# Rounded score products, reordered transfers and later sample steps in the attention loop of a decoder layer

## The edit

The order of the gate slices, the caches and the output weights on the queue is changed, the stage ring has three buffers for four, and the sample steps are spread over one sample a turn and put later: their VectorE start from turn 5 to 28, their products from turns 8 to 11 to turns 32 to 39, from 27 to 30 to turns 55 to 62, the other steps likewise. Scores were one float32 product with 64 partitions of contraction. They become two products of rounded operands over 128 partitions: the query's high part stands on one half of the partitions and its low part on the other, the key's high part (copied by ScalarE) is in both halves, and a second product takes the key's low part (VectorE). ScalarE makes the high part of the query in each turn, GpSimd the low part. The reduction writes into the ring of probabilities and the exponential works in place. The squares of tile 0 and the square root of the norm move from ahead of the loop into turns 2 to 9. The softplus of the step sizes moves two tiles later in the projection. The diff, cut to its core (the layout of some tiles, the semaphores' names, the softplus and the turn numbers of the smaller sample steps are left out):

```diff
+NSTG = 3
 ALPHA = 2.0 ** 0.25
 LN_EPS = 1e-5
 RMS_EPS = 1e-5
...
         gwh, gwl = (cut(RW + 4096 * i, KC, 512, whole=rounded) for i in range(2))
-        stage = [cut(RX + 6400 + 512 * i, 512) for i in range(4)]
+        stage = [cut(RX + 6400 + 512 * i, 512) for i in range(NSTG)]
         nrow = YA[:, 0, :]
 
         AW = P + NMETA + P
         A0 = R1 + 4288
-        sS = [cut(A0 + AW * i, AW) for i in range(3)]
+        KH = [cut(at, NTOK, whole=rounded) for at in (C1, RYA + 4096, A0, RX + 7936)]
...
@@ -417,9 +420,9 @@
 
             for m in range(first, last):
                 j, k = divmod(m, KC)
-                if m >= 4:
-                    sp.wait_ge(S["wl_dv"], FT + 1 + m - 3)
-                sp.dma_start(stage[m % 4], io["w_t"][2 + j][:, k, :]).then_inc(st_in[m % 4], 16)
+                if m >= NSTG:
+                    sp.wait_ge(S["wl_dv"], FT + 1 + m - NSTG + 1)
+                sp.dma_start(stage[m % NSTG], io["w_t"][2 + j][:, k, :]).then_inc(st_in[m % NSTG], 16)
 
         def sp_gates(sp):
             sp.wait_ge(S["bcg_fr"], KC // 2)
...
@@ -429,12 +432,12 @@
                 sp.dma_start(vm[NMETA * r:NMETA * (r + 1), :, HD * r:HD * (r + 1)],
                              vd[0:NMETA, META, 0:KVH * HD].rearrange("m (g d) -> m g d", g=KVH)).then_inc(S["meta_in"], 16)
             sp.wait_ge(S["c_mm"], N_Z)
-            sp_gate_slices(sp, 0, 4)
+            sp_gate_slices(sp, 0, KC + NSTG)
             sp_caches(sp)
-            sp_gate_slices(sp, 4, KC + 4)
+            sp_gate_slices(sp, KC + NSTG, 2 * KC + NSTG)
             sp.wait_ge(S["sa_mm"], 4)
             sp.dma_start(wo_a, io["w_o"][:, 0:KC // 2, :]).then_inc(S["wo_in"], 16)
-            sp_gate_slices(sp, KC + 4, 3 * KC)
+            sp_gate_slices(sp, 2 * KC + NSTG, 3 * KC)
             sp.wait_ge(S["s_mm"], N_ATT)
             sp.dma_start(wo_b, io["w_o"][:, KC // 2:, :]).then_inc(S["wo_in"], 16)
             sp_residual(sp)
...
@@ -662,18 +665,24 @@
 
             def scores(i):
                 b, h = divmod(i, H)
-                g, r0 = h // QPK, HD * (h % 2)
-                q = qT[r0:r0 + HD, h // 2, PR0 + P * b:PR0 + P * (b + 1)]
-                key = kd[r0:r0 + HD, g, :]
+                g, q = h // QPK, Q2[i % 4]
+                pe.wait_ge(S["q_pl"], i + 1)
+                if b == 0 and h % QPK == 0:
+                    pe.wait_ge(S["kl_dv"], g + 1)
                 if i >= 2:
                     pe.wait_ge(S["s_dv"], i - 1)
                 out = pb[i % 2]
+
+                def product(to, cols):
+                    pe.matmul(to, q, KH[g][:, cols], start=True, stop=False)
+                    return pe.matmul(to, q, kl[:, g, cols], start=False, stop=True)
+
                 if b == 0:
-                    ins = pe.matmul(out[:, P:AW], q, key[:, SEQ0:PR0 + P], start=True, stop=True)
+                    ins = product(out[:, P:AW], slice(SEQ0, PR0 + P))
                 else:
-                    pe.matmul(out[:, P:P + NMETA], q, key[:, SEQ0:PR0], start=True, stop=True)
+                    product(out[:, P:P + NMETA], slice(SEQ0, PR0))
                     both = out[:, 0:2 * (P + NMETA)].rearrange("p (a s) -> p a s", a=2)[:, :, 0:P]
-                    ins = pe.matmul(both, q, key[:, PR0 + P * (b - 1):PR0 + P * (b + 1)], start=True, stop=True)
+                    ins = product(both, slice(PR0 + P * (b - 1), PR0 + P * (b + 1)))
                 ins.then_inc(S["s_mm"], 1)
 
...
@@ -727,37 +736,37 @@
             def columns(n, pair):
                 return slice(n * H + 8 * pair, n * H + 8 * (pair + 1))
 
-            if 8 <= i < 12:
-                if i == 8:
+            if 32 <= i < 40:
+                if i == 32:
                     pe.wait_ge(S["sa_dv"], 1)
                     pe.wait_ge(S["cache_in"], 16 * (2 * NSAMP + 3))
-                for n in (2 * (i - 8), 2 * (i - 8) + 1):
+                for n in (i - 32,):
                     for pair in range(KVH // 2):
                         c = columns(n, pair)
                         q = qs[:, pair, :, :, n].rearrange("q p r -> q (p r)")
                         pe.matmul(pb[7][:, c], Ks[:, n, pair, :], q, start=True, stop=True)
                         ins = pe.matmul(pb[7][0:NMETA, P + c.start:P + c.stop], Km[:, n, pair, :], q, start=True, stop=True)
-                if i == 11:
+                if i == 39:
                     ins.then_inc(S["sa_mm"], 1)
-            if i == 15:
+            if i == 43:
                 pe.wait_ge(S["sa_dv"], 2)
                 pe.transpose(pb[7][:, 2 * P:3 * P], sT[:, 0:P], ident)
                 pe.transpose(pb[7][:, 3 * P:3 * P + NMETA], sTm[0:NMETA, 0:P], ident[0:NMETA, 0:NMETA])\
                   .then_inc(S["sa_mm"], 1)
-            if i == 23:
+            if i == 51:
                 pe.wait_ge(S["sa_dv"], 4)
                 pe.transpose(pb[7][:, 0:P], s2[:, 0:P], ident)
                 pe.transpose(pb[7][0:NMETA, P:2 * P], s2[:, P:P + NMETA], ident).then_inc(S["sa_mm"], 1)
-            if 27 <= i < 31:
-                if i == 27:
+            if 55 <= i < 63:
+                if i == 55:
                     pe.wait_ge(S["sa_ac"], 2)
-                for n in (2 * (i - 27), 2 * (i - 27) + 1):
+                for n in (i - 55,):
                     for pair in range(KVH // 2):
                         c = columns(n, pair)
                         v = slice(2 * pair * HD, 2 * (pair + 1) * HD)
                         ins = group(pe, pb[7][:, 2 * P + c.start:2 * P + c.stop],
                                     [(Vs[:, n, v], pTs[:, c]), (Vm[0:NMETA, n, v], pTm[0:NMETA, c])])
-                if i == 30:
+                if i == 62:
                     ins.then_inc(S["sa_mm"], 1)
 
...
@@ -1095,20 +1104,39 @@
             act_gate(act, N_Z - 2)
             act_squares(act, 4, N_Z - 2)
             act_gate(act, N_Z - 1)
-            act_squares(act, 0, N_Z)
-            act.wait_ge(S["rms_dv"], 1)
-            act.activation(rstd[:, :, :], rstd[:, :, :], ACT.Sqrt).then_inc(S["rms_ac"], 1)
+
+        def act_keys(act, g):
+
+            if g == 1:
+                act.wait_ge(hs_out[2], 32)
+            if g == 2:
+                act.wait_ge(S["out_d"], 16)
+            act.copy(KH[g][:, SEQ0:NTOK], kd[:, g, SEQ0:NTOK]).then_inc(S["kh_ac"], 1)
+
+        def act_queries(act, i):
+
+            b, h = divmod(i, H)
+            r = slice(HD * (h % 2), HD * (h % 2) + HD)
+            if i >= 4:
+                act.wait_ge(S["s_mm"], i - 3)
+            act.copy(Q2[i % 4][r, :], qT[r, h // 2, PR0 + P * b:PR0 + P * (b + 1)]).then_inc(S["q_ac"], 1)
 
         def act_attention(act):
+            act.wait_ge(S["small_out"], 80)
+            act_keys(act, 0)
+            act_queries(act, 0)
+            act_queries(act, 1)
+            act_keys(act, 1)
             for i in range(N_ATT + 5):
+                if i + 2 < N_ATT:
+                    act_queries(act, i + 2)
+                if i in (3, 6):
+                    act_keys(act, i // 3 + 1)
                 if i < N_ATT:
                     b, h = divmod(i, H)
                     lo = 0 if b else P
                     act.wait_ge(S["s_dv"], i + 1)
-                    if i >= 8:
-                        act.wait_ge(S["pm_pl"], i // QPK - 1)
-                        act.wait_ge(S["t_mm"], i // QPK * QPK - 4)
-                    act.activation(pS[i % 8][:, lo:AW], sS[i % 3][:, lo:AW], ACT.Exp, bias=anm[b % 2][:, h:h + 1], scale=-1.0,
+                    act.activation(pS[i % 8][:, lo:AW], pS[i % 8][:, lo:AW], ACT.Exp, bias=anm[b % 2][:, h:h + 1], scale=-1.0,
                                    accum_out=als[b % 2][:, h:h + 1]).then_inc(S["p_ac"], 1)
                 j = i - 2
                 if 0 <= j < N_ATT and j % 2:
...
@@ -1126,6 +1154,11 @@
                     act.activation(e, e, ACT.Exp).then_inc(S["es_ac"], 1)
                 for m in splits_at(i):
                     act_split(act, m)
+                if i == 2:
+                    act_squares(act, 0, N_Z)
+                if i == 6:
+                    act.wait_ge(S["rms_dv"], 1)
+                    act.activation(rstd[:, :, :], rstd[:, :, :], ACT.Sqrt).then_inc(S["rms_ac"], 1)
                 u = gate_at(i, UNIT + 4)
                 if u is not None:
                     act_gate(act, N_Z + u)
...
         def act_split(act, m):
 
             c, k = divmod(m, KC)
-            act.wait_ge(st_in[m % 4], 16 * (m // 4 + 1))
+            act.wait_ge(st_in[m % NSTG], 16 * (m // NSTG + 1))
             if c == 0:
                 act.wait_ge(S["c_mm"], N_Z)
             elif k < KC - 1:
                 act.wait_ge(S["wk_mm"], (KC - 1) * (c - 1) + k + 1)
             else:
                 act.wait_ge(S["c_mm"], N_Z + NT * c)
-            act.copy(gwh[:, k, :], stage[m % 4]).then_inc(S["wh_ac"], 1)
+            act.copy(gwh[:, k, :], stage[m % NSTG]).then_inc(S["wh_ac"], 1)
 
...
@@ -1488,9 +1530,6 @@
```

(112 more changed lines are left out.)

## What the kernel has to compute

```python
def banded_attention(q, k, v, meta_k, meta_v, pos, sinks):
    ...
    s_band = jnp.einsum('bnqkgd,bnskd->bnkgqs', qb, k_band).astype(jnp.float32) * scale
    s_meta = jnp.einsum('bnqkgd,bmkd->bnkgqm', qb, meta_k).astype(jnp.float32) * scale
    ...
    probs = softmax_with_sink(jnp.concatenate([s_band, s_meta], axis=-1), sinks).astype(v.dtype)
    out = (jnp.einsum('bnkgqs,bnskd->bnqkgd', probs[..., :2 * BLOCK], v_band)
           + jnp.einsum('bnkgqm,bmkd->bnqkgd', probs[..., 2 * BLOCK:], meta_v))

def window_attention_step(q, k_new, v_new, meta_k, meta_v, win_k, win_v, sinks):
    ...
    keys = jnp.concatenate([meta_k.astype(k_new.dtype), win_k.astype(k_new.dtype), k_new], axis=1)
    vals = jnp.concatenate([meta_v.astype(v_new.dtype), win_v.astype(v_new.dtype), v_new], axis=1)
    ...
    s = jnp.einsum('ntkgd,nskd->nkgts', qg, keys).astype(jnp.float32) * scale
    ...
    return jnp.einsum('nkgts,nskd->ntkgd', probs, vals).reshape(n, t, Q_DIM)

def merge_branches(y_attn, y_ssd, g_a, g_s, w_o):
    return (jax.nn.sigmoid(g_a) * y_attn + jax.nn.sigmoid(g_s) * y_ssd) @ w_o
```

## The kernel as it stood

| what | value |
| --- | --- |
| median of 3 runs | 1160.13 us (1160.08 to 1164.72) |
| the profiled execution's own time | 1153.93 us |
| its span | 1152.1 us |
| mean granted TensorE clock | 0.862 |
| TensorE busy | 886.1 us (77%) |
| VectorE, ScalarE, GpSimd busy | 457.3, 282.5, 143.5 us |

### Its profile

How to read it: one execution, slowest core, us unless ns; L and a number is a source line. 1 busy time by engine, 2 the same in 40 slices (tenths; PEclk the granted TensorE clock), 3 DMA queues, 4 the chain that set the end, 5 groups by cost and what they waited for, 6 DMA issues and landing times. The chain is left out here.

```text
span 1152.1 us, 11689 instructions
## 1 busy us (share of the span) xinstructions
PE 886.1 (77%) x4475; PEld 610.3 (53%) x4475; DVE 457.3 (40%) x973; ACT 282.5 (25%) x711; POOL 143.5 (12%) x108
## 2 busy tenths in 40 slices
PE   6999997488888407999999999980887777777800
PEld 6998986366666306787777856460322223223300
DVE  6766089565855303333345425224111111111167
ACT  5343231223635402323234212020111101101120
POOL 0000254345300000000000001013000000000053
PEclk9999999588889555987899999995898898898955
DMA  7232122970354411004003500544999999998041
GB/s 277 93 91 75 45 73 91 404 295 1 99 163 148 125 63 42 1 1 146 2 1 110 184 1 25 231 193 174 391 423 424 428 424 423 428 423 375 34 167 73
DMA packets 41751, 206.42 MB, mean 179 GB/s; under 512 B 8614, under 2 KB 9094, under 8 KB 31890
## 3 DMA queue, kind: packets, MB, share of 16 engines
q1 hardware_dynamic: 35264, 182.61, 40.7%
q0 software_dynamic: 3984, 14.17, 3.5%
q10 hardware_dynamic: 2448, 8.91, 1.9%
HBM read 167.82 MB, written 37.76 MB: 178 GB/s over the span
## 5 line engine op out<-in xcount | busy, mean ns | idle before, releaser
L532 PE MATMUL bank<-r_r,w_r 128*128 128x268 f32 x416 | 120.8, 291 | 15.0 <-DVE w_r L1322 10.2
L534 PE MATMUL bank<-r_r,w_r 128*128 128x268 f32 x416 | 120.3, 289 | 0.0
L533 PE MATMUL bank<-y_r,w_r 128*128 128x268 f32 x416 | 120.1, 289 | 0.0
L533 PE MATMUL bank<-w_r,r_r 128*128 128x512 f32 x240 | 100.5, 419 | 0.0
L532 PEld LDWEIGHTS bank<-r_r,w_r 128*128 128x128 f32 x416 | 79.8, 192 | 15.5 <-DVE w_r L1322 10.2
L533 PEld LDWEIGHTS bank<-y_r,w_r 128*128 128x128 f32 x416 | 79.8, 192 | 0.0
L534 PEld LDWEIGHTS bank<-r_r,w_r 128*128 128x128 f32 x416 | 79.7, 192 | 0.0
L898 PE MATMUL bank<-small_f,x_f 128*128 128x128 f32 x136 | 23.0, 323 | 68.9 <-DMA x_f<-scr_x 68.9
L532 PE MATMUL bank<-w_r,r_r 128*128 128x512 f32 x160 | 73.2, 457 | 2.4 <-ACT x_f L1186 2.3
L525 PE MATMUL bank<-x_f 128*128 128x512 f32 (+1 forms) x160 | 69.6, 593 | 0.0
L534 PE MATMUL bank<-w_r 128*128 128x512 f32 x160 | 67.1, 419 | 0.0
(11 more groups left out here) (319 smaller groups left out, 1738.5 us busy)
## 6 DMA issues: line engine op xcount, KB each, us to landing
w_f<-in_w_gu SPq DMA_DIRECT2D x12, 2048.0 KB, 25.5
x_f<-in_w_gu SPq DMA_DIRECT2D x11, 2048.0 KB, 25.3
y_f<-in_w_gu SPq DMA_DIRECT2D x10, 2048.0 KB, 25.6
scr_x<-y_f SPq DMA_DIRECT2D x1, 16384.0 KB, 53.8
w_f<-in_w_f SPq DMA_DIRECT2D x26, 512.0 KB, 3.7
w_f<-in_w_d SPq DMA_DIRECT2D x12, 1024.0 KB, 23.1
x_f<-in_w_d SPq DMA_DIRECT2D x11, 1024.0 KB, 23.0
x_f<-scr_x SPq DMA_DIRECT2D x17, 512.0 KB, 26.4
```

What stands on the lines that cost most here:

```text
L532: pe.matmul(out, ah, bh, start=start, stop=False)
L533: pe.matmul(out, ah, bl, start=False, stop=False)
L534: return pe.matmul(out, al, bh, start=False, stop=stop)
```

## Expected

The prediction took the kernel, where the change acts, as bound first by transfers, then by TensorE. It summed 1160 - 36 - 7 + 2 + 7 = 1126 us, with a higher clock making 1123 us likeliest, range 1106 to 1142.

## On the chip

The changed kernel takes 1100.23 us (median of 4 runs, 1094.44 to 1102.57) against 1160.11 us for the kernel before on the same chip (4 runs). The profiled execution took 1100.49 us, its span is 1098.7 us, its mean granted TensorE clock 0.876 (0.862 before). Two executions count as slow and are left out of the ratios of the experiments: one of 1165.8 us of the kernel before, and one of 1810.0 us of the kernel with three parts undone.

What follows compares the result with a forecast made beforehand.

Steps and rivals of the forecast that it cites:

- the softplus: Softplus of the step sizes in the projection, ahead of the attention loop: the prediction does not mention it and counts nothing.
- the wait at the start of the loop: Gate-weight slices queued behind sample caches as the attention loop opens: eleven slices first takes the wait away, 36 us saved.
- the rounded products: Attention-loop scores on TensorE: two rounded products replace each float32 one, fewer passes, 0.15 us saved per turn, 7 us.
- The costs: Losses in the attention loop: 2 us for the moved square root, 7 us for slices behind an output-weight transfer.
- the square root between exponentials: Square root moved between exponentials in the attention loop: about 2 us lost.
- slices behind the output weights: From turn 61 ScalarE needs slices queued behind an output-weight transfer released only at turn 62: 7 us lost.
- The clock: TensorE's granted clock: a fuller loop start keeps it above the present low stretch, making 1123 us likeliest instead of 1126.
- The strongest way to be slower: Three stage buffers and the ScalarE-GpSimd-TensorE chain pace all 64 turns: 0.8 us each, 51 us, 1168 us; slower: chance 0.04.

Runs made afterwards that it cites:

- the kernel with three parts undone: Changed kernel with float32 score product, softplus ahead of the rotary tiles, and caches behind the first three slices: 1167.3 us, ratio 1.0093 to the kernel before.

## Looking back

### Why the prediction was wrong

The main cause of the 60 us is the order of transfers on one queue. Before, the second quartet of gate-weight slices stood behind the sample caches; ScalarE waited 41.4 us for one slice, and the whole attention loop stood still. The change issues eleven slices first. Putting the caches back behind the first slices, and nothing else, makes the first 16 turns 79.0 us long instead of 35.0, with equal busy times, and takes the kernel from 0.947 to 0.991 of the time before, about 50 us. That kernel has the sample steps late, so their place alone does not remove the wait; whether it is needed beside the order was not tried.

The forecast said 1123 us, with 1106 to 1142 as the range; 1100.2 us was measured. The direction and the main mechanism were right. The sum was some 23 us short. The step that failed outright is the softplus, a term of about 12 us that was put at nothing; beside it two terms were mis-sized, the wait at the start of the loop (36 us for 44) and the rounded products (7 us for 13). These are the steps:

- **The wait at the start of the loop, forecast 36 us.** Right in kind, too small in size. With the caches put back the stage grew by 44.0 us, and the whole kernel by 0.043 of the time before, about 50 us. ScalarE's wait was 44.9 us in that kernel. The forecast had waits of 37.7 us (TensorE) and 41.4 us (ScalarE) in the trace and counted 36, without saying what it took off; what is left in the changed loop is small (ScalarE's waits for slices were 2.4 us in all at its start). A part of the 44 us may belong to the test, which has three slices ahead of the caches where the kernel before had four (ScalarE waits 44.9 us against 41.4 us). The caches, which were to have some 70 us to land, were issued from 392.2 us and first read at 448.5 us; no wait for them shows.

- **The softplus, forecast at nothing.** This is the term that the sum left out without a reason, although the change moves it. Before, VectorE waited 12.9 us for ScalarE's half of the softplus before the rotary tiles, and everything up to the loop hung on that. With the step moved behind two tiles the wait is 0.2 us, and the first score reduction comes at 374.6 instead of 386.6 us. With the softplus alone put back it comes at 386.3 us, and the kernel takes 1.3% of the time before more, about 15 us at the median; two of its four executions, at the changed kernel's clock, lie about 11 us above it, two at a lower clock more. The rows that the forecast went by begin at 375 us, so this wait is not among them. Over all the traces the loop starts at 373.1 to 375.9 us without the wait and at 381.5 to 386.6 us with it. This row alone would have taken the forecast to about 1111 us.

- **The rounded products, forecast 7 us.** Mis-sized. At full clock 12 turns took 28.1 us with the two rounded products and 31.3 us with the float32 product, 0.27 us a turn and not 0.15; for 48 turns 13 us. With the float32 product put back in the whole loop the kernel took 1.7% of the time before more, about 20 us at the median: two of its four executions lie about 14 us above the changed kernel, and two, at a lower mean clock (0.866 against 0.877), about 27 us. In the profile, which is of one of the latter, turns 48 to 62 ran at a clock of 0.76 against 0.90. Whether the longer products have a part in that lower clock is not shown. The forecast took the saving from records whose durations overlap (438 ns each, two for a product) and gave no working for its 0.15 us. The starts of the records tell the pace: from the first score product to TensorE's next other work it is 0.82 us with the float32 product, in the kernel before and in the test alike, and 0.55 us with the rounded ones, in the mean of twelve turns at full clock. The Trainium skill, in FP8 and Floating Point Precision under TensorE Precision Notes, says that a true FP32 product takes four passes through the array. With one pass for a rounded one, which the page does not state, the two passes saved on 272 columns at 2.4 GHz come to an estimate of 0.23 us a turn; the measured 0.27 us agrees roughly.

- **The costs, forecast 2 us (the square root between exponentials) and 7 us (slices behind the output weights).** The size fits, the make-up is shown in part. With the caches' order, the softplus and the float32 product all put back, what remains of the change made the kernel 0.9% slower than before, 11 us; but that holds the smaller ring and the later sample steps as well, so it is not these two costs alone. The trace shows the second: at turn 61 ScalarE waits 9.4 us for a slice behind the output weights. Of the first it shows one more load of ScalarE's function tables in the changed kernel, 1.28 us (17 against 16); no run tried it alone. Moving the slices ahead of those weights took the wait down to 2.9 us at most and turns 48 to 62 from 57.1 to 46.7 us, but no change of the whole could be resolved (0.948 against 0.947 of the time before), since an earlier stage was slower in that profile. The stretch from the last reduction to the end of the gates also grew, from 91.9 to 103.2 us, and did not shrink with the slices moved ahead (102.2 us); it lies beside a lower clock (0.92 against 1.00) and a wait of 4.6 us for the sample outputs, which now are copied in turn 64. Which of the two made it was not tried.

- **The clock, forecast to stay higher than in the low stretch at the start, 3 us.** It did there, and fell later. The granted clock is 0.79 against 0.62 in the first 16 turns and 1.00 against 0.69 in turns 28 to 31, but 0.84 against 0.89, 0.90 against 1.00 and 0.92 against 1.00 in the three stretches from turn 32 to the end of the gates; the mean is 0.876 against 0.862. No run tells what this is worth. The 44 us that the wait adds are waiting and no slower work, since TensorE's busy time in the first 16 turns is 26.9 us with the wait and without it.

- **The strongest way to be slower**, three stage buffers and a chain that paces every turn (ScalarE makes the query's high part, GpSimd the low part, then TensorE may start), did not come about: in turns 16 to 27 a turn takes 28.1 / 12 = 2.34 us, less than the 31.3 / 12 = 2.61 us without that chain.

Set together by the stretches of the traces: 8 us more than counted at the start of the loop, 12 us for the softplus and 6 us more for the products are 26 us, less 2 us more of costs, against the 23 us that the sum was short. By whole times the three parts are worth 72 us when all are put back at once (85 us when put back one by one), where the forecast had 43, and what remains costs 11 us, where it had 9. That 72 - 11 gives the 60 us measured follows from how the two are taken and is no check; that the stretches add up to 44 + 12 + 13 = 69 us beside the 72 is one.

### What to carry to other kernels

A diff that is named by one idea can move a second wait elsewhere; go through all its hunks and look up the wait at each place, also far ahead of the stage that the change is about. Here one row of VectorE's waits in the projection was worth 12 to 15 us. Where several engines work through queues in order, a load that is not needed for long must stand behind those that are needed now; the price of the wrong order here was the time that the loads in front took, some 45 us, and it shows as one long wait of a single instruction. Read the pace of TensorE from the length of like turns at equal clock, not from the durations of overlapping records.

### What the runs showed of the hardware that was not expected

The same turns of the same work took two different times by the granted clock alone: turns 32 to 47, with the sample's small score products, 53.5 us at a mean clock of 0.84 in the changed kernel, and 61.4 and 61.6 us at 0.69 and 0.70 in two kernels that differ from it only elsewhere (the output weights behind all slices; the softplus put back). It is 8 us that an edit far away seems to win or lose, and larger than several of the effects under test. Whole executions of one kernel differ likewise: with the softplus put back two took 1106.4 and 1106.8 us at a mean clock of 0.876, and two 1116.6 and 1117.0 us at 0.865.

The queue's own issue can be held up. In the changed kernel the first of eight copies of 1 KB behind the cache loads took SyncE 17.65 us to issue, where a load of a cache before it took about half a microsecond:

```profile
396.35 0.47 SPq L408 DMA_DIRECT2D x_f<-in_meta_k  x1
...
398.35 17.65 SPq L412 DMA_DIRECT2D x_f<-x_f  x1
```

All that stands behind such an instruction on the queue is late by that time before its transfer has even begun. With the caches put back ahead of the slices these eight copies took 22.15 us to issue, the next slices were issued from 401.13 us, and ScalarE had the first of them only at 422.91 us, 21.8 us later, where a slice landed in 3.4 us in the median before. The two times together make the wait of 44.9 us that ScalarE has in that kernel.
